# Dot products that take X from two PSUM banks in the last step, with one bank left for the jobs that VectorE empties there

## The chip, the cores and the metric

One NeuronCore of one Trainium2 chip runs the whole program. The metric is the device time of one execution in microseconds, as the median of several runs. TensorE (PE in the profile), VectorE (DVE), ScalarE (ACT) and GpSimd (POOL) have instruction queues of their own and meet only at semaphores; SyncE (SP) issues the plain DMAs, GpSimd issues the indirect ones.

## The reference, cut to what matters

Two layers run over 512 prompt rows and 8 sample rows, 1024 features wide. Each layer is a recurrent mixer, a layer norm, the expert layer below, a second norm and a gated embedding. The change touches the expert layer:

```python
def peer_ffn(x, w_q, subkeys, u_tab, v_tab):      # x: tokens x 1024
    # for each token and each of 8 heads: the 16 best of 128*128 experts
    expert = i1[...] * N_KEYS + i2[...]           # tokens x 8 x 16
    gate = softmax(best)
    act = gelu(einsum('thkd,td->thk', u_tab[expert], x))
    return einsum('thk,thkd->td', gate * act, v_tab[expert])
```

So each token has 128 experts, and each expert is one row of 1024 float32 of `u_tab` (a dot with the token's x) and one of `v_tab` (added to the token's sum). All of it is float32.

## The kernel before

The prompt is four tiles of 128 tokens (`X[:, 0:4, :]`, in SBUF), and the 8 sample tokens lie in `X[0:8, 4, :]`. For each tile and each expert slot j, one indirect DMA brings 128 rows of 4 KB (512 KB), one per token, into one of six buffers `GU` (from `u_tab`), and another into one of six buffers `GV` (from `v_tab`). A *row* of the schedule is such a pair. `ROWS` lists 1040 of them: four steps (two tiles each) of 256 rows, with 8 sample rows put in the middle of steps 1 and 3. Groups g = 0 to 7 are the prompt tiles of both layers in order; step 3, the last, is rows 776 to 1039: g = 6 (tile 2, rows 776 to 903), the sample rows 904 to 911, g = 7 (tile 3, rows 912 to 1039).

Every engine walks the same *ticks* t. At tick t VectorE runs `dot(t)` (multiply the fetched rows by X, sum along the row, line 1792; for a sample row line 1799, twice, on halves that TensorE broadcasts into PSUM), GpSimd issues the fetch of `GU` for row t + 6 and of `GV` for row t + 6 - 24 (line 1040), ScalarE makes a diagonal matrix of the weights for row t - 21 (line 1296), and TensorE multiplies it with `GV` of row t - 24 into the sum Y, two PSUM banks (line 854). The fetch of `GU` row i waits until dot i - 6 is done, that of `GV` row i until TensorE has used row i - 6. In steps 0 to 2 a quarter of the rows is added on VectorE in place of TensorE (`add_row`, line 1837); in step 3 that is so only in the last 24 rows.

Beside the rows runs paced work (`TICK` gives each stage its tick). In steps 0 to 2 it is the next half's mixer. In step 3 there is no mixer, only the embedding of the first two tiles (`EMBED` 2, ticks 801 to 869), of tile 2 and the sample (3, ticks 939 to 1008) and, after the last row, of tile 3 (4). Each of these does norms on VectorE, turns X into XT on TensorE, and then, four times for each tile, `pg` (16 records of TensorE, line 828, bank ring A) and `pp` (line 833, ring D); VectorE empties `pp` one tick later (line 1698). VectorE also searches the best experts of the next groups (`search`, lines 1703 to 1752) up to tick 886.

PSUM: three banks A for jobs that ScalarE empties (some by VectorE), two banks D for jobs that VectorE empties, `SCP` (one bank, mixer scores, not used in step 3), and Y (two banks). A job takes its ring's next bank and waits until the job two before it (three in ring A) is emptied. In step 3 the jobs of ring D are: `pp`, `et` (one job that turns the sample's expert numbers, tick 880) and `xb` (the sample's broadcast, two per sample row, ticks 904 to 911).

ScalarE at tick t does exps, gelus, the diagonal, `begin_sum` (line 1308, copies X to YS for groups that VectorE shares in) and then the paced work.

Of the kernel before, what the change touches and what calls it, by code (L numbers as in the profile page):

```python
# [4 lines left out]
D, T, NP, NS = 1024, 520, 512, 8  # L5
# [62 lines left out]
FIRST = {}  # L68
STEP_AT = []
# [39 lines left out]
def groups_before(v):  # L109
    return len({r[:2] for r in ROWS[:v]})  # L110


def tile_of(g):
    return (g // 2 % 2) * 2 + g % 2
# [11 lines left out]
LN_NO, X1_NO, X2_NO, X_NO = {}, {}, {}, {}  # L126
# [186 lines left out]
min_ready pexp_ready p_ready p_used sc_copied sct_ready km_ready s_ready z_ready sq_ready  # L313
rms_ready on_scaled on_ready mv_ready rstd_ready x1_ready x2_ready sg_used lb_ready small_init
u_used v_used v_added sum_begun idx_ready top_read gate_ready gelu_ready w_ready diag_ready y_read
sample_found sample_gate sample_known sample_idx sample_gelu sample_w""".split()
DMASIGNALS = "consts_loaded small_loaded lnp_loaded pt_loaded ss_loaded ss_stored y_stored".split()


def build(nc, x_in, wstream, ptab, small, lnp, lblog, st_in, consts, utab, vtab, y_out, st_p, st_s):  # L320
    fp32, i32, u32 = mybir.dt.float32, mybir.dt.int32, mybir.dt.uint32
    ALU = mybir.AluOpType
    ACT = mybir.ActivationFunctionType
    AX = mybir.AxisListType

    ctx = ExitStack()
    with ctx:
        def sb(name, *shape, dt=fp32):
            return ctx.enter_context(nc.sbuf_tensor(name, list(shape), dt))

        X = sb("X", 128, 5, D)
# [80 lines left out]
        WS8 = sb("WS8", 128, NS, NS)  # L412

        A = [ctx.enter_context(nc.psum_tensor(f"A{i}", [128, 512], fp32)) for i in range(3)]
        DB = [ctx.enter_context(nc.psum_tensor(f"D{i}", [128, 512], fp32)) for i in range(2)]
        SCP = ctx.enter_context(nc.psum_tensor("SCP", [128, 512], fp32))
        Y = ctx.enter_context(nc.psum_tensor("Y", [128, D], fp32))
        BANKS = {"A": A, "D": DB}
        SCSUM = SCP[SCROWS, 0:HP].rearrange("p (c j) -> p c j", j=CH)
        SCB = sb("SCB", 128, 2, CH, 2)  # L420

        sems = {n: ctx.enter_context(nc.semaphore(n)) for n in SIGNALS + DMASIGNALS}
        full = {r: ctx.enter_context(nc.semaphore(f"{r}_full")) for r in "AD"}
        free = {r: ctx.enter_context(nc.semaphore(f"{r}_free")) for r in "AD"}
# [14 lines left out]


        JOB, COUNT = {}, {"A": 0, "D": 0}
        ITEM, LAST_USE = {}, []

        def wait_full(eng, *name):
            ring, j = JOB[name]
            eng.wait_ge(full[ring], j + 1)
            return BANKS[ring][j % len(BANKS[ring])]

        def wait_emptied(eng, *name):
            ring, j = JOB[name]  # L450
# [28 lines left out]
        def heads_before(i):  # L479
            return HEADS[SEQ[i - 1]] if i else []  # L480
# [27 lines left out]
        def _(pe):  # L508
            def bank(ring, *name):
                j = COUNT[ring]  # L510
                JOB[name] = (ring, j)
                COUNT[ring] = j + 1
                n = len(BANKS[ring])
                if j >= n:
                    pe.wait_ge(free[ring], j - n + 1)
                return BANKS[ring][j % n]

            def done(last, *name):
                last.then_inc(full[JOB[name][0]], 1)
# [341 lines left out]
            for t in range(NTICK):  # L861
                if t < NROW and ROWS[t][0] == "s":
                    j = ROWS[t][2]
# [216 lines left out]
        def _(act):  # L1080
# [19 lines left out]
            def mixer(s):  # L1100
# [58 lines left out]
                def head_norms(heads):  # L1159
                    for hd in heads:  # L1160
                        rows, r = 96 if hd < 8 else 128, roots(hd)
                        b = wait_full(act, "ms", s, hd)
                        emptied(nc.scalar.activation(r[0:rows, 0:w], b[0:rows, 0:w], ACT.Ln,
                                                     bias=const("eps", rows)), "ms", s, hd)
                    act.drain()
                    for hd in heads:
                        rows, r = 96 if hd < 8 else 128, roots(hd)
                        nc.scalar.activation(r[0:rows, 0:w], r[0:rows, 0:w], ACT.Exp, scale=-0.5) \
                            .then_inc(sems["rms_ready"], 1)
# [12 lines left out]
                for i, f in enumerate(SEQ):  # L1182
# [28 lines left out]
                    if 1 <= i < 5:  # L1211
# [4 lines left out]
                        elif s:  # L1216
                            wait_full(act, "turn", s - 1, 3)
                        nc.scalar.activation(SCCOPY, SCP[SCROWS, 0:HP], ACT.Copy).then_inc(sems["sc_copied"], 1)
                    head_norms(heads_before(i))
# [67 lines left out]
            def diagonal(v):  # L1287
                kind, g, j = ROWS[v]
                if v not in DIAG_NO:
                    return  # L1290
                if j % TOPK == 0:
                    act.wait_ge(sems["w_ready"], PH * g + j // TOPK + 1)
                k = DIAG_NO[v]
                if k >= NDIAG:
                    act.wait_ge(sems["v_used"], PE_NO[DIAGONALS[k - NDIAG]])
                nc.scalar.activation(DIAG[:, k % NDIAG, :], ident, ACT.Copy, scale=WGT[:, g % 2, j:j + 1]) \  # L1296
                    .then_inc(sems["diag_ready"], 1)

            def begin_sum(t):

                if t < LAG + 1 or t - LAG - 1 >= NROW:
                    return
                v = t - LAG - 1
                kind, g, j = ROWS[v]
                if kind == "b" and j == 0 and g in SHARED:
                    if v:
                        act.wait_ge(sems["y_read"], groups_before(v))
                    nc.scalar.activation(YS[:, :], X[:, tile_of(g), :], ACT.Copy, scale=ALPHA) \
                        .then_inc(sems["sum_begun"], 1)

            def exps(t):
                for what in SEARCH.get(t - 3, []):
                    if what[0] == "s":
                        if what[3] == 3:
                            L, grp = what[1:3]
                            act.wait_ge(sems["sample_found"], 2 * L + grp + 1)
                            nc.scalar.activation(GQ[:, grp, :], GQ[:, grp, :], ACT.Exp) \
                                .then_inc(sems["sample_gate"], 1)
                    elif what[2] == 3:
                        gate(what[0], what[1])  # L1320

            def gate(g, h):
                act.wait_ge(sems["idx_ready"], PH * g + h + 1)
                p = GATE[:, g % 3, h * TOPK:(h + 1) * TOPK]
                nc.scalar.activation(p, p, ACT.Exp).then_inc(sems["gate_ready"], 1)

            def gelus(t):

                if 2 <= t <= NROW + 1:
                    kind, g, j = ROWS[t - 2]  # L1330
                    if kind == "b" and j % TOPK == TOPK - 1:
                        act.wait_ge(sems["u_used"], t - 1)
                        c = slice(j + 1 - TOPK, j + 1)
                        nc.scalar.activation(WGT[:, g % 2, c], SCORE[:, g % 2, c], ACT.Gelu) \
                            .then_inc(sems["gelu_ready"], 1)
                    if kind == "s" and j == NS - 1:
                        act.wait_ge(sems["u_used"], t - 1)
                        nc.scalar.activation(WS[:, :], SSC[:, :], ACT.Gelu).then_inc(sems["sample_gelu"], 1)
# [8 lines left out]
            for t in range(NTICK):  # L1347
                exps(t)
                gelus(t)
                if 0 <= t + AHEAD - LAG < NROW:  # L1350
                    diagonal(t + AHEAD - LAG)
                begin_sum(t)
                work.run(t)
            work.run()
            Paced(embedding(4)).run()
# [3 lines left out]
        def _(dve):  # L1359
            def emptied(ins, *name):  # L1360
                next_drained(*JOB[name])
                ins.then_inc(free[JOB[name][0]], 1)
# [424 lines left out]
            def dot(t):  # L1787
                kind, g, j = ROWS[t]
                u = GU[:, t % RU, :]
                dve.wait_ge(u_fetched[t % RU], 16 * (t // RU + 1))  # L1790
                if kind == "b":
                    nc.vector.scalar_tensor_tensor(out=u, in0=u, scalar=1.0, in1=X[:, tile_of(g), :], op0=ALU.mult,  # L1792
                                                   op1=ALU.mult, accum_out=SCORE[:, g % 2, j:j + 1]) \
                        .then_inc(sems["u_used"], 1)
                    return
                for half in range(2):
                    b = wait_full(dve, "xb", g, j, half)
                    uh = u[:, half * 512:(half + 1) * 512]
                    emptied(nc.vector.scalar_tensor_tensor(out=uh, in0=uh, scalar=1.0, in1=b[:, :], op0=ALU.mult,
                                                           op1=ALU.mult, accum_out=SSH[:, half, j:j + 1]),  # L1800
                            "xb", g, j, half)
                dve.drain()
                nc.vector.tensor_tensor(SSC[:, j:j + 1], SSH[:, 0, j:j + 1], SSH[:, 1, j:j + 1], ALU.add) \
                    .then_inc(sems["u_used"], 1)
# [230 lines left out]
```

## Time and profile before

| what | value |
|---|---|
| three runs | 3844.66, 3845.56 (median) and 3866.25 us |
| profiled execution | span 3851.6 us from the first to the last instruction; the page gives no further time for it |
| granted TensorE clock, mean over the span | 0.920 |
| busy share of the span | PE 84%, DVE 71%, ACT 25%, POOL 64% |
| DMA | 1269.90 MB, 1090.65 MB of it by the indirect fetches; mean 330 GB/s |

In the profile a row's idle time stands in brackets with what ended it. `issue` there means that the engine waited for nothing that the profile shows. POOL's rows of line 1040 are the time that GpSimd takes to issue one fetch, not the time of the transfer. All windows are in us from the span's start; the dots of step 3 run from 3005.3 to 3780.3, in eight windows named a to h below.

### The profile page before, as it was taken

The numbers are of one execution on the slowest core, as the hardware profiler recorded it, in microseconds if no ns is written. First come the engines' busy times: TensorE is split into PE (matmuls) and PEld (weight loads), VectorE is DVE, ScalarE is ACT, GpSimd is POOL, SyncE is SP. The second block draws the span as 40 slices with busy tenths as digits, with TensorE's granted clock in tenths as the row PEclk, the third lists the DMA queues.
The fourth block names the chain that finished last, engine by engine and source line by source line (L and its number), as shares of the span: only waits on it lengthen the run. The fifth ranks groups of instructions, "written<-read, shape, count | busy, mean of one in ns | idle before, by whom it ended". The sixth has DMA issues, their size and how long they took to land. (4 is left out here: it accounts for less than half of the span.)

```text
span 3851.6 us, 40057 instructions
## 1 busy us (share of the span) xinstructions
PE 3243.2 (84%) x12680; PEld 1885.7 (49%) x12680; DVE 2752.6 (71%) x6292; ACT 959.3 (25%) x1957; POOL 2446.7 (64%) x2164
## 2 busy tenths in 40 slices
PE   8897597899878799788788799999888779786877
PEld 7576364555445366344465256555556335222433
DVE  1636878887688987767678986788768878745443
ACT  2421122333122223223212222233311223112211
POOL 0002455777776656767776654777877677778773
PEclk9778898999989999988789999998999999999999
DMA  5025898999999899988999989999999999999996
GB/s 183 34 77 192 284 334 300 361 351 353 378 378 410 316 346 377 358 310 325 361 365 405 357 293 332 357 344 326 378 367 366 395 353 379 409 370 339 383 397 247
DMA packets 331042, 1269.90 MB, mean 330 GB/s; under 512 B 38336, under 2 KB 39616, under 8 KB 313808
## 3 DMA queue, kind: packets, MB, share of 16 engines
q0 software_dynamic: 299520, 1090.65, 75.7%
q1 hardware_dynamic: 31312, 176.67, 11.9%
q8 instruction: 104, 1.70, 0.2%
q14 instruction: 106, 0.87, 0.1%
HBM read 1259.74 MB, written 7.44 MB: 329 GB/s over the span
## 5 line engine op out<-in xcount | busy, mean ns | idle before, releaser
L854 PE MATMUL Y<-GV,DIAG 128*128 128x512 f32 x3296 | 1694.8, 649 | 396.3 <-DMA GV<-in_vtab,IDX 344.1
L1040 POOL DMA_INDIRECT GU<-in_utab,IDX x1024 | 1178.6, 1151 | 575.5 <-issue 270.0
L1040 POOL DMA_INDIRECT GV<-in_vtab,IDX x1024 | 1167.9, 1140 | 531.6 <-issue 252.4
L1792 DVE SCALAR_TENSOR_TENSOR GU<-GU,X 128x1024 f32<-128x1024 f32 x1024 | 1237.8, 1224 | 335.1 <-DMA GU<-in_utab,IDX 333.4
L854 PEld LDWEIGHTS Y<-GV,DIAG 128*128 128x128 f32 x3296 | 632.5, 204 | 1224.5 <-issue 960.4
L549 PE MATMUL A<-XT,WR 128*128 128x264 f32 (+1 forms) x2496 | 586.1, 392 | 27.7 <-issue 15.4
L549 PEld LDWEIGHTS A<-XT,WR 128*128 128x128 f32 x2496 | 486.7, 196 | 154.9 <-issue 81.6
L1296 ACT ACTIVATE DIAG<-C,WGT 128x128 f32<-128x128 f32 x824 | 298.1, 391 | 511.2 <-PE Y L854 312.7
L1837 DVE SCALAR_TENSOR_TENSOR YS<-GV,WGT,YS 128x1024 f32<-128x1024 f32 x200 | 258.8, 1294 | 44.9 <-DMA GV<-in_vtab,IDX 26.6
L768 PE MATMUL D<-WR,R 96*128 96x256 f32 (+3 forms) x800 | 191.3, 397 | 20.8 <-POOL R L1014 20.8
L768 PEld LDWEIGHTS D<-WR,R 96*128 96x128 f32 (+3 forms) x800 | 142.6, 180 | 77.0 <-POOL R L1014 22.7
L828 PE MATMUL A<-WR,XT 128*128 128x256 f32 (+1 forms) x640 | 148.4, 386 | 0.7 <-ACT XT L1088 0.7
L582 PE MATMUL A<-WR,XT 128*128 128x256 f32 (+1 forms) x640 | 143.9, 379 | 0.0
L828 PEld LDWEIGHTS A<-WR,XT 128*128 128x128 f32 (+1 forms) x640 | 110.8, 174 | 48.6 <-issue 20.1
L602 PE MATMUL SCP<-R,C 128*32 128x64 f32 (+3 forms) x512 | 99.2, 345 | 39.1 <-DVE R L1502 39.1
L582 PEld LDWEIGHTS A<-WR,XT 128*128 128x128 f32 (+1 forms) x640 | 108.1, 170 | 41.5 <-issue 15.3
L1007 POOL TENSOR_TENSOR RS<-R 96x256 f32<-96x256 f32 (+3 forms) x24 | 16.7, 696 | 159.9 <-DVE R L1589 126.7
L602 PEld LDWEIGHTS SCP<-R,C 128*32 128x32 f32 x512 | 52.3, 123 | 101.8 <-issue 53.0
L1663 DVE SCALAR_TENSOR_TENSOR X<-X,D 128x256 f32<-128x256 f32 (+1 forms) x40 | 16.7, 418 | 114.8 <-PE D L768 114.8
L1157 ACT ACTIVATE R<-R 128x1024 f32<-128x1024 f32 (+1 forms) x64 | 47.0, 734 | 190.6 <-DVE R L1491 190.4
L1706 DVE MAX8 VV<-R 128x8 f32<-128x128 f32 x272 | 66.3, 285 | 37.3 <-ACT R L1250 24.9
L1262 ACT ACTIVATE R<-A 128x256 f32<-128x256 f32 (+1 forms) x64 | 24.5, 387 | 265.7 <-PE A L549 265.7
(214 smaller groups left out, 2950.7 us busy)
## 6 DMA issues: line engine op xcount, KB each, us to landing
WR<-in_wstream SPq DMA_DIRECT2D x96, 1024.0 KB, 8.0
WR<-in_wstream SPq DMA_DIRECT2D x36, 1280.0 KB, 9.4
GU<-in_utab,IDX POOLq DMA_INDIRECT x1024, 7.0
GV<-in_vtab,IDX POOLq DMA_INDIRECT x1024, 7.0
R<-in_lnp SPq DMA_DIRECT2D x14, 512.0 KB, 8.9
SS<-in_st_in SPq DMA_DIRECT2D x12, 384.0 KB, 6.3
out_st_s<-SS SPq DMA_DIRECT2D x12, 384.0 KB, 6.7
WR<-in_wstream SPq DMA_DIRECT2D x16, 256.0 KB, 6.9
```

Source lines behind the costliest of these rows:

```text
L549: last = nc.tensor.matmul(b[:, 0:w], wv[:, k, c * 128:(c + 1) * 128], XT[:, k, 0:w], start=(k == 0), stop=(k == KT - 1))
L582: last = nc.tensor.matmul(b[rows, 0:256], XT[:, k, l * 128:l * 128 + WID[n]], wt[:, k, :], start=(k == 0), stop=(k == KT - 1))
L602: last = nc.tensor.matmul(SCSUM[:, :, 0:wd], C[:, at + 30 - 2 * i:at + 62 - 2 * i], P[:, step % 2, k, :, 0:wd], start=(step % 4 == 0 and k ...
L768: last = nc.tensor.matmul(b[0:WID[n], 0:256], OT[0:rows, hd, l * 128:l * 128 + WID[n]], wt[0:rows, hd, :], start=(hd == EARLY[0]), stop=(h ...
L828: last = nc.tensor.matmul(b[0:w, 0:256], XT[:, k, l * 128:l * 128 + w], wg[:, k, :], start=(k == 0), stop=(k == KT - 1))
L854: last = nc.tensor.matmul(Y[0:rows, c], scaled, GV[:, v % RV, c], start=(j == 0), stop=(j == end - 1))
L1040: pool.indirect_dma_start(ring[:, i % places, :], None, table, bass.IndirectOffsetOnAxis(ap=idx, axis=0)).then_inc(fetched[i % places], 16)
L1157: nc.scalar.activation(p, p, ACT.Exp).then_inc(sems["pexp_ready"], 1)
L1296: nc.scalar.activation(DIAG[:, k % NDIAG, :], ident, ACT.Copy, scale=WGT[:, g % 2, j:j + 1]) \
L1706: nc.vector.max(v, a)
L1792: nc.vector.scalar_tensor_tensor(out=u, in0=u, scalar=1.0, in1=X[:, tile_of(g), :], op0=ALU.mult, op1=ALU.mult, accum_out=SCORE[:, g % 2, ...
L1837: nc.vector.scalar_tensor_tensor(out=YS[:, :], in0=GV[:, v % RV, :], scalar=WGT[:, g % 2, j:j + 1], in1=YS[:, :], op0=ALU.mult, op1=ALU.ad ...
```

## The change

`D1` and `SCP` become one tensor `XP` of two banks next to each other (the mixers use its halves as before). In step 3 the prompt dots (g = 6 and 7) read X from `XP` in place of SBUF. ScalarE copies tile 2 into it at tick 774 and tile 3 at tick 906 (`copy_x`), and the first dot of each group waits for the copy. Since D1 is then taken, the jobs of ring D from `pp` of embedding 2 on, `et` of the second layer and `xb` of the second layer use D0 alone (`alone`), and each waits until the job just before it is emptied.

```diff
-        DB = [ctx.enter_context(nc.psum_tensor(f"D{i}", [128, 512], fp32)) for i in range(2)]
-        SCP = ctx.enter_context(nc.psum_tensor("SCP", [128, 512], fp32))
+        D0 = ctx.enter_context(nc.psum_tensor("D0", [128, 512], fp32))
+        XP = ctx.enter_context(nc.psum_tensor("XP", [128, D], fp32))
+        DB = [D0, XP[:, 0:512]]
+        SCP = XP[:, 512:D]
...
+        D1_LAST = []
+        def alone(name):
+            return name[0] == "pp" and name[1] >= 2 or name[0] in ("et", "xb") and name[1] == 1
+        def bank_of(ring, name, j):
+            return BANKS[ring][0 if alone(name) else j % len(BANKS[ring])]
...
             def bank(ring, *name):
...
-                n = len(BANKS[ring])
+                n = 1 if alone(name) else len(BANKS[ring])
+                if alone(name) and ring == "D" and not D1_LAST:
+                    D1_LAST.append(j)
...
                 if j >= n:
                     pe.wait_ge(free[ring], j - n + 1)
-                return BANKS[ring][j % n]
+                return bank_of(ring, name, j)
...
+            def copy_x(t):
+                if t == STEP_AT[3] - 2:
+                    act.wait_ge(sems["x1_ready"], X1_NO[3, 2])
+                    act.wait_ge(sems["sc_copied"], 16)
+                    act.wait_ge(free["D"], D1_LAST[0])
+                    wait_full(act, "turn", 3, 3)
+                    nc.scalar.activation(XP[:, :], X[:, 2, :], ACT.Copy).then_inc(sems["xp_ready"], 1)
+                if t == FIRST["s", 1] + 2:
+                    act.wait_ge(sems["u_used"], FIRST["s", 1])
+                    nc.scalar.activation(XP[:, :], X[:, 3, :], ACT.Copy).then_inc(sems["xp_ready"], 1)
...
                 begin_sum(t)
+                copy_x(t)
                 work.run(t)
...
                 if kind == "b":
-                    nc.vector.scalar_tensor_tensor(out=u, in0=u, scalar=1.0, in1=X[:, tile_of(g), :], op0=ALU.mult,
+                    x = X[:, tile_of(g), :]
+                    if g >= 6:
+                        x = XP[:, :]
+                        if j == 0:
+                            dve.wait_ge(sems["xp_ready"], g - 5)
+                    nc.vector.scalar_tensor_tensor(out=u, in0=u, scalar=1.0, in1=x, op0=ALU.mult,
                                                    op1=ALU.mult, accum_out=SCORE[:, g % 2, j:j + 1]) \
```

## Rows read from the trace of the kernel before

**Rows 1.** Groups of POOL's instructions in step 3: busy us, mean ns, idle before.

```profile
L1040 POOL DMA_INDIRECT GV<-in_vtab,IDX x257 | 286.5, 1115 | 93.1 <-issue 58.9 <-PE Y L854 34.2
L1040 POOL DMA_INDIRECT GU<-in_utab,IDX x253 | 282.2, 1116 | 91.1 <-issue 72.0 <-DVE GU L1792 11.5 <-DVE SSC L1803 7.6
```

**Rows 2.** Windows a to h: PE, PEld, DVE, ACT, POOL busy (count), clock, DMA share, GB/s.

```profile
3005.30:3104.00 98.70, 71.97 (x169) 28.99 (x167) 85.37 (x259) 25.91 (x59) 68.94 (x62) 0.93 0.99 378
3104.00:3202.40 98.40, 72.72 (x184) 32.35 (x184) 72.10 (x184) 25.78 (x54) 77.64 (x69) 0.98 0.97 357
3202.40:3296.20 93.80, 86.51 (x255) 47.65 (x256) 83.83 (x258) 29.59 (x58) 72.77 (x66) 1.00 1.01 391
3296.20:3386.00 89.80, 64.94 (x141) 23.30 (x140) 60.81 (x161) 14.45 (x38) 66.33 (x63) 0.90 1.03 411
3386.00:3430.60 44.60, 42.90 (x93) 15.96 (x92) 22.58 (x62) 6.02 (x16) 29.64 (x30) 1.00 0.94 348
3430.60:3573.40 142.80, 98.17 (x209) 32.09 (x208) 71.71 (x120) 24.68 (x57) 113.22 (x98) 0.96 0.96 355
3573.40:3718.80 145.40, 124.95 (x353) 58.46 (x352) 65.45 (x121) 27.77 (x65) 113.44 (x101) 0.96 1.00 384
3718.80:3780.30 61.50, 47.12 (x95) 16.38 (x93) 30.08 (x51) 8.54 (x22) 42.70 (x44) 0.97 1.03 409
```

**Rows 3.** Timeline of POOL in window f: start us, us.

```profile
3493.02 1.80 POOL L1040 DMA_INDIRECT GU<-in_utab,IDX  x1 [0.30 <-issue]
3495.13 0.94 POOL L1040 DMA_INDIRECT GV<-in_vtab,IDX  x1 [0.30 <-issue]
```

**Rows 4.** Timeline of DVE in the same place.

```profile
3492.78 1.23 DVE L1792 SCALAR_TENSOR_TENSOR GU<-GU,X 128x1024 f32<-128x1024 f32 x1 [2.11 <-DMA GU<-in_utab,IDX]
3495.88 1.23 DVE L1792 SCALAR_TENSOR_TENSOR GU<-GU,X 128x1024 f32<-128x1024 f32 x1 [1.86 <-DMA GU<-in_utab,IDX]
```

**Rows 5.** Timeline of DVE in window h.

```profile
3776.49 1.22 DVE L1792 SCALAR_TENSOR_TENSOR GU<-GU,X 128x1024 f32<-128x1024 f32 x1 [1.33 <-DMA GU<-in_utab,IDX]
3779.05 1.23 DVE L1792 SCALAR_TENSOR_TENSOR GU<-GU,X 128x1024 f32<-128x1024 f32 x1 [1.33 <-DMA GU<-in_utab,IDX]
```

**Rows 6.** Line 1799 (ns min/median/max); timeline around two instructions of line 1851.

```profile
L1799 DVE SCALAR_TENSOR_TENSOR GU<-GU,D x32: 679/686/689, 1653.1 to 3413.6; 128x512 f32<-128x512 f32 x32
...
3452.89 1.22 DVE L1851 SCALAR_TENSOR_TENSOR X<-X,Y 128x1024 f32<-128x1024 f32 x1 [2.15 <-PE Y L854]
3453.09 0.93 POOL L1040 DMA_INDIRECT GV<-in_vtab,IDXS  x1 [0.30 <-PE Y L854]
...
3475.58 1.21 DVE L1851 SCALAR_TENSOR_TENSOR X<-X,Y 8x1024 f32<-8x1024 f32 x1 [1.98 <-PE Y L854]
3475.95 3.93 POOL L1040 DMA_INDIRECT GV<-in_vtab,IDX  x1 [0.30 <-issue]
```

**Rows 7.** Timeline of PE and DVE at the first sample row (904).

```profile
3384.80 1.98 PE L866 MATMUL D<-X,C 8*128 8x512 f32 x4
3386.03 0.69 DVE L1799 SCALAR_TENSOR_TENSOR GU<-GU,D 128x512 f32<-128x512 f32 x1 [3.27 <-PE D L866]
3386.71 1.98 PE L854 MATMUL Y<-GV,DIAG 128*128 128x512 f32 x4
3388.63 1.98 PE L866 MATMUL D<-X,C 8*128 8x512 f32 x4
```

**Rows 8.** Line 1308 on ACT; timeline of ACT and DVE where step 3 begins.

```profile
L1308 ACT ACTIVATE YS<-X x7: 1041/1057/1059, 419.9 to 3476.8; 128x1024 f32<-128x1024 f32 x7
...
3008.44 0.39 ACT L1296 ACTIVATE DIAG<-C,WGT 128x128 f32<-128x128 f32 x1
3009.70 0.60 ACT L1250 ACTIVATE R<-A 128x512 f32<-128x512 f32 x1 [0.87 <-PE A L782]
3021.39 1.27 DVE L1792 SCALAR_TENSOR_TENSOR GU<-GU,X 128x1024 f32<-128x1024 f32 x1 [3.52 <-DMA GU<-in_utab,IDX]
```

**Rows 9.** Timeline of PE in the last embedding, between two `pp`.

```profile
3834.30 3.62 PE L828 MATMUL A<-WR,XT 128*128 128x256 f32 x16
```

More of the change, by code:

```diff
@@ L315 @@
 u_used v_used v_added sum_begun idx_ready top_read gate_ready gelu_ready w_ready diag_ready y_read
-sample_found sample_gate sample_known sample_idx sample_gelu sample_w""".split()
+xp_ready sample_found sample_gate sample_known sample_idx sample_gelu sample_w""".split()
 DMASIGNALS = "consts_loaded small_loaded lnp_loaded pt_loaded ss_loaded ss_stored y_stored".split()
@@ L446, in wait_full @@
             eng.wait_ge(full[ring], j + 1)
-            return BANKS[ring][j % len(BANKS[ring])]
+            return bank_of(ring, name, j)
         def wait_emptied(eng, *name):
@@ L512, in bank @@
                 COUNT[ring] = j + 1
-                n = len(BANKS[ring])
+                n = 1 if alone(name) else len(BANKS[ring])
+                if alone(name) and ring == "D" and not D1_LAST:
+                    D1_LAST.append(j)
+                assert not D1_LAST or alone(name) or ring == "A"
                 if j >= n:
                     pe.wait_ge(free[ring], j - n + 1)
-                return BANKS[ring][j % n]
+                return bank_of(ring, name, j)
             def done(last, *name):
```

## The prediction, made before the change was run

> **What bounds the kernel now.** The change reaches only step 3 (dots from 3005.3 to 3780.3, 775 us of the span of 3851.6), so I read that stretch alone. First the table of windows [rows 2], then POOL's groups [rows 1], the timeline where the rate is low [rows 3, 4] and where it is high [rows 5], and last the rows nearest to what the change adds [rows 6 to 9].
>
> In the windows look at GB/s. It tops out at 411 (window d), 409 in h; there a row takes 2.56 us (dots at 3776.49 and 3779.05 [rows 5]) and each dot waits for its fetch: the transfers are the limit. In b, e and f it is only 348 to 357. There look at POOL: busy time plus the 0.30 us that stands as `issue` before each fetch [rows 3] is 77.6 + 69 x 0.30 = 98.3 of 98.4 us in b, and 113.2 + 98 x 0.30 = 142.6 of 142.8 us in f [rows 2]. GpSimd never rests there, so issuing is the limit and not the transfer.
>
> Why is issuing slow? A fetch takes 0.94 us to issue alone, and 1.80 us when a dot is already running: the fetch of 3493.02 began 0.24 us into the dot of 3492.78, which ended at 3494.01, and the fetch ended at 3494.82, 0.81 us behind it; the fetch after it took 0.94 [rows 3, 4]. So a fetch that meets a dot waits for the dot's end. It also keeps meeting it: the next dot follows 3.10 us later (3495.88), where 2.56 would do. Over step 3 the mean fetch takes 1.115 us [rows 1], 0.177 more than alone: 510 x 0.177 = 90 us of GpSimd's time.
>
> **What the change does to the fetches.** The dot's second operand goes to PSUM. Does a fetch then still wait? The nearest row is the same kind of instruction with its second operand in PSUM: line 1851 at 3452.89 (128x1024, X from SBUF, Y from two PSUM banks) ran to 3454.11, and a fetch begun inside it at 3453.09 took 0.93 us [rows 6]; held, it would have taken 1.83. Against it stands one row: the fetch of 3475.95 began inside line 1851 on 8 partitions and took 3.93 us [rows 6]. It ended behind the two prompt dots that followed, so I put it down to those, but it is why the hold keeps a chance below. With no dot holding, a fetch takes 0.94 + 0.30 = 1.24 us of GpSimd, a row 2.48, which is under the transfers' 2.56: the transfers become the limit wherever VectorE and TensorE allow.
>
> The Trainium skill has a rule that speaks against this ("SBUF — State Buffer", section Who interferes with whom): a tensor_tensor with both inputs in SBUF was seen not to stall GpSimd's DMAs, because it takes only the shared read interface and the writing of descriptors needs the write interface. The 1.80 us above disagree for this indirect fetch. By that rule nothing would be gained, which is a case of the third rival.
>
> So each window shrinks to the transfers' time at 411 GB/s, unless an engine's own work is longer [rows 2]:
> - a: 98.7 x 378/411 = 90.8, up to 7.9 saved; VectorE has 85.4 of work in it
> - b: 98.4 x 357/411 = 85.5 (GpSimd 69 x 1.24 = 85.6); 12.8 saved
> - c: 93.8 x 391/411 = 89.2, up to 4.6; TensorE has 86.5, VectorE 83.8
> - d and h: at the limit already, 0
> - e: the sample rows, TensorE busy 42.9 of 44.6, 0
> - f: 142.8 x 355/411 = 123.3 (GpSimd 121.5); 19.5 saved
> - g: 145.4 x 384/411 = 135.8, up to 9.6; TensorE has 125.0
>
> I take b and f whole, 32.3, since d and h show that the limit is reached where nothing else is full, and half of a, c and g, 11, since there an engine is busy for nine tenths of the time and its work comes in clumps. Sum 43; both ends for the range are 32 and 54. Other VectorE instructions with two SBUF operands (the searches' 256-wide ones, the norms) still hold; 0 to 4 us of that, I take 2.
>
> **The dot itself.** Line 1799 takes 0.686 us for 512 elements with the operand in PSUM, the prompt dot 1.22 to 1.23 for 1024 in SBUF [rows 4, 6]: the difference, 0.54, is 512 more elements at the same pace as the first, so nothing is left for PSUM; line 1851's 1.22 with Y says the same. I take 0. The Trainium skill ("VectorE: DVE Perf Modes", section on the TRN2 errata) gives a PSUM source 120 cycles of fixed cost against 58, an estimate of 65 ns a dot; by it 256 dots would add 17 us to VectorE, of which only a and c could feel a part. The rows above show none of it.
>
> **One bank for ring D.** For a sample row TensorE now writes half 0, waits until VectorE has emptied it, and only then writes half 1. Half 0 is done about 0.99 after 3384.80 (half of 1.98), the dot on it begins at 3386.03, 0.24 later, and takes 0.69 + 0.08 for its accumulator's read; with some 0.1 back to TensorE that is 1.1 us that TensorE stands still, where today it goes on with half 1 at once [rows 7]. Behind it on TensorE stand half 1 and the sum of row t - 24, so a tick grows from 3.83 (3384.80 to 3388.63) to 4.9 us. Half 1 is emptied beside that sum (1.98), so no second wait. Eight ticks: 9 us, and on the path, because in e TensorE is the limit and the transfers, at 348 GB/s, already run dry. Bounds 5 (if the queue of fetches still has work) and 11.
>
> The `pp` jobs wait for the `pp` before, which is 16 other matmuls back: 3.62 us in the last embedding [rows 9], and about five ticks in step 3. VectorE needs well under 0.8 us to empty one (256 wide, where line 1799 takes 0.69 for 512 [rows 6]). I cost it at 0; uncovered, 20 jobs at 1.1 would be 22 us, but the 3.62 us would have to vanish for it. `et` is one job.
>
> **The copies.** Each is 1.06 us on ScalarE by line 1308 [rows 8]. The first stands behind the diagonal of 3008.44 in ScalarE's order, so it runs from 3008.83 to about 3009.9; the first dot began at 3005.3 and now waits for it, with all of VectorE's queue (the searches) behind it: 4.7 us. The next evacuation of scores (3009.70) moves by 0.2. But at 3021.39 VectorE waits 3.52 us for a fetch [rows 8], in a window whose transfers run on with a backlog, so most of the delay is slack; 0 to 4.7, I take 2. The second copy stands six ticks ahead of the dot that needs it, some 23 us at 3.83, and its own wait is for dots that are over by then: 0, and GpSimd and SP are not touched.
>
> **Sum.** 43 - 2 - 9 - 2 = 30 us off. The profiled span of 3851.6 would become 3821.6; it lies 6 us above the runs' median of 3845.56, and I take the difference over unchanged: 3815.5 us. A change of 1%, 38 us, is about what a measurement of this kernel can tell from none.
>
> **The rivals.**
> 1. *The limit is reached everywhere*: a, c and g too, and the copy's wait is slack. 54 - 5 to 9 = 45 to 49 off, 3798. For it: d holds 411 with VectorE busy for 60.8 of 89.8. Against: the 85.4 of 90.8 us that VectorE needs in a.
> 2. *The transfers are the bound even in b and f* (ends on the other side). The DMA share is 0.96 and 0.97 there, hardly less than the 1.03 of d; if the engines are that busy, what GpSimd wins is spent waiting for landings, and the single bank of the sample rows decides: 9 + 2 us on top, 3857 (3851 to 3861 by the bounds of the two). It decides once the gain is under 11. Against: the share stays near 1 while the rate falls by 14%, so it is a poor gauge of what could be moved, while a GpSimd without a gap is a plain one.
> 3. *The hold does not go away*, because it hangs on the dot's output or its first operand, as the 3.93 us would allow. Then fetches still take 1.8 us beside a dot, the gain is 0, and the time is 3857 as well. Against: 0.93 us at 3453.09.
> 4. *The dot from two banks is slower.* In a to d VectorE works 302 of 381 us, so 128 dots may grow by 0.6 us each before it is the bound; at twice the time (1.07 more) that half would take 58 us longer, the time about 3875. Against: lines 1799 and 1851.
>
> **How the numbers follow.** Forecast 0.57 (15 to 40 off), rival 1 0.23, rival 2 0.11, rival 3 0.05, rival 4 0.04. Faster by over 1%, under 3807: rival 1 and the top of the forecast, 0.28. Slower by over 1%: rival 4 and a little, 0.04. Between: 0.68. The range takes in rival 1 but for its tail, and the lower half of what rivals 2 and 3 give; rival 4, their upper half and the tail, some 0.16, stay outside: 3794 to 3856.
>
> **What the profile after would show.** POOL's groups in step 3 with a mean near 0.95 in place of 1.115; no fetch of 1.5 to 2 us beside a dot; windows b and f at 400 GB/s or more, rows there 2.56 to 2.65 us apart; dots of 1.22 us; sample rows 4.9 us apart, with TensorE waiting for VectorE before half 1; one wait of some 4 us for ScalarE before the first dot. I am wrong if the fetches are short and the rate stays at 355 (rival 2), if they stay long (rival 3), if the dots take over 1.4 us (rival 4), or if the half with the searches speeds up as much as the other (rival 1).

## The result, and the profile after

The changed kernel takes 3834.66 us (median of 20 runs, 3822.14 to 3855.13), the kernel before 3854.95 in the 20 runs beside them: a ratio of 0.9948, 95% interval 0.9934 to 0.9962, or 20 us (15 to 25) off. That is faster beyond doubt, and still less than the 1% that the prediction took as the least that a measurement tells from none. The predicted 3815.5 was worked out from a median of three runs, 3845.56, that lies 9 us under the median of the 20 runs beside the changed kernel; the gain itself was put at 30. So of the 19 us between 3815.5 and 3834.66 some 9 are that base and 10 the gain. The gain lies in the forecast's 15 to 40, the time only in the wider range of 3794 to 3856.

The profiled spans are 3851.6 and 3822.8, 28.8 us apart. When row 760 begins, ahead of anything that the change touches, the execution after is already 5.8 us early (2946.4 against 2952.2), so some 23 us of the difference belong to the change. GpSimd's groups in step 3 (busy us, mean ns, idle before) stand against [rows 1]:

```profile
L1054 POOL DMA_INDIRECT GV<-in_vtab,IDX x256 | 242.4, 947 | 118.6 <-issue 61.1 <-PE Y L868 56.3 <-DVE GU L1824 1.2
L1054 POOL DMA_INDIRECT GU<-in_utab,IDX x251 | 237.1, 945 | 126.1 <-issue 57.3 <-DVE GU L1824 47.5 <-DVE SSC L1835 21.4
```

A fetch takes 0.946 us in the mean where it took 1.115, and GpSimd now waits for row buffers (`PE Y`, `DVE GU`) for over 100 us where that was 46. The windows a to h, cut at the same rows, stand against [rows 2]:

```profile
3004.10:3096.80 92.70, 68.45 (x148) 26.32 (x147) 84.62 (x257) 24.97 (x56) 56.57 (x61) 0.91 0.99 380
3096.80:3184.70 87.90, 72.27 (x188) 32.28 (x187) 70.89 (x183) 25.65 (x54) 66.88 (x70) 1.00 1.03 410
3184.70:3276.80 92.10, 85.81 (x252) 48.17 (x252) 83.05 (x258) 29.61 (x58) 59.51 (x64) 0.98 1.00 384
3276.80:3366.70 89.90, 62.27 (x138) 22.30 (x138) 60.46 (x161) 15.13 (x39) 60.24 (x64) 0.94 1.03 411
3366.70:3429.90 63.20, 56.40 (x91) 18.88 (x92) 22.55 (x62) 5.96 (x16) 24.63 (x27) 0.78 0.70 241
3429.90:3554.10 124.20, 95.08 (x212) 31.33 (x211) 71.19 (x119) 24.96 (x58) 93.81 (x100) 1.00 1.03 410
3554.10:3690.50 136.40, 123.16 (x353) 57.88 (x353) 64.91 (x121) 27.78 (x65) 91.58 (x98) 0.97 1.03 411
3690.50:3750.60 60.10, 45.78 (x94) 15.58 (x92) 29.98 (x51) 8.54 (x22) 40.07 (x44) 1.00 1.03 409
```

Read the first number behind the window's bounds and the last of the line. Windows b, f and g now run at 410 to 411 GB/s; the stretches are shorter by 6.0 (a), 10.5 (b), 1.7 (c), -0.1 (d), 18.6 (f), 9.0 (g) and 1.4 us (h), 47.1 together. Against that, window e, with the sample rows, is 18.6 us longer, its rate is 241 GB/s and its clock 0.78.

Where the timeline of [rows 3, 4] showed a fetch held beside a dot, the two lines of a dot and two fetches that begin inside dots now read:

```profile
3492.76 1.22 DVE L1824 SCALAR_TENSOR_TENSOR GU<-GU,XP 128x1024 f32<-128x1024 f32 x1 [2.75 <-DMA GU<-in_utab,IDX]
...
3495.55 1.15 DVE L1824 SCALAR_TENSOR_TENSOR GU<-GU,XP 128x1024 f32<-128x1024 f32 x1
```

```profile
3493.62 0.94 POOL L1054 DMA_INDIRECT GU<-in_utab,IDX  x1 [0.30 <-issue]
...
3496.11 0.94 POOL L1054 DMA_INDIRECT GU<-in_utab,IDX  x1 [0.30 <-issue]
```

Both fetches began under a running dot (0.86 and 0.56 us in) and took what a fetch takes alone. Counted over step 3, 215 fetches after began inside a dot, and none took more than 0.99 us. Before, 92 began 0.1 to 1.0 us into a dot; they took 1.04 us or more, and 87 of them ended 0.79 to 0.83 us behind that dot's end, however far into it they began. The dots are no longer than before, 1.215 us in the mean over 256 (1.223).

The sample rows of [rows 7], TensorE's timeline at the first of them and farther on:

```profile
3365.51 1.12 PE L880 MATMUL D<-X,C 8*128 8x512 f32 x2
3367.49 1.12 PE L880 MATMUL D<-X,C 8*128 8x512 f32 x2 [0.86 <-DVE GU L1831]
3368.54 1.98 PE L868 MATMUL Y<-GV,DIAG 128*128 128x512 f32 x4
3370.45 1.12 PE L880 MATMUL D<-X,C 8*128 8x512 f32 x2
...
3401.06 3.62 PE L868 MATMUL Y<-GV,DIAG 128*128 128x512 f32 x4
```

The first tick is the predicted one: half 0, a wait of 0.86 us for VectorE, half 1, the sum, 4.94 us from 3365.51 to 3370.45. Later the same sum takes 3.62 us, not 1.98. From 3374 to 3418 the granted clock goes to and fro between 1.00 and 0.50, the 2.4 and the 1.2 GHz level:

```profile
3366.70:3374.00 7.30, 5.65 (x11) 1.85 (x12) 2.66 (x8) 0.64 (x2) 3.02 (x4) 1.00 1.03 409
3374.00:3414.00 40.00, 34.85 (x48) 10.16 (x46) 9.38 (x33) 2.01 (x5) 11.27 (x12) 0.70 0.59 192
```

In the kernel before, the eight sample rows (3386.0 to 3414.4) take 28.4 us at a clock of 1.00; after, 48.6 at 0.75. Of these 20.2 us, 8 x 1.11 = 8.9 are the longer tick, and the other 11.3 are what is left for the lower clock. TensorE's own rows agree: it is idle for 6.8 us (8 x 0.86) and busy for 41.8 instead of 28.4. The run e5 below, whose sample rows are as after, repeats the 48.5 us and the steps of the clock.

Last, the first copy, against [rows 8], on ACT and on DVE:

```profile
3002.96 1.02 ACT L1332 ACTIVATE XP<-X 128x1024 f32<-128x1024 f32 x1
...
3004.08 1.22 DVE L1824 SCALAR_TENSOR_TENSOR GU<-GU,XP 128x1024 f32<-128x1024 f32 x1 [4.15 <-ACT XP L1332]
...
3020.97 1.22 DVE L1824 SCALAR_TENSOR_TENSOR GU<-GU,XP 128x1024 f32<-128x1024 f32 x1
```

The first dot waits 4.15 us, rows 760 to 776 take 57.7 us instead of 53.1, and rows 777 to 780 then take 9.9 instead of 15.3: the waits for fetches that followed (3.52 us at 3021.39 [rows 8]) are gone.

### The profile page after: what moved, and what is told of

The parts are those of the page before. It is cut to its first block and busy times, and to the rows that moved or that the text cites. A ratio compares the mean times of both kernels' runs of the same rounds, so it can differ in the third digit from the quotient of the medians.

```text
span 3822.8 us, 40063 instructions
## 1 busy us (share of the span) xinstructions
PE 3243.2 (85%) x12680; PEld 1884.7 (49%) x12680; DVE 2750.8 (72%) x6292; ACT 961.6 (25%) x1959; POOL 2380.2 (62%) x2164
## 5 line engine op out<-in xcount | busy, mean ns | idle before, releaser
L1054 POOL DMA_INDIRECT GU<-in_utab,IDX x1024 | 1134.4, 1108 | 597.6 <-issue 258.5
L1054 POOL DMA_INDIRECT GV<-in_vtab,IDX x1024 | 1141.1, 1114 | 547.8 <-issue 256.8
L1824 DVE SCALAR_TENSOR_TENSOR GU<-GU,X 128x1024 f32<-128x1024 f32 x768 | 929.0, 1225 | 139.8 <-DMA GU<-in_utab,IDX 138.2
L1824 DVE SCALAR_TENSOR_TENSOR GU<-GU,XP 128x1024 f32<-128x1024 f32 x256 | 306.8, 1215 | 153.2 <-DMA GU<-in_utab,IDX 148.7
L616 PE MATMUL XP<-R,C 128*32 128x64 f32 (+3 forms) x512 | 97.4, 341 | 40.3 <-DVE R L1529 40.3
L596 PEld LDWEIGHTS A<-WR,XT 128*128 128x128 f32 (+1 forms) x640 | 108.1, 170 | 41.5 <-issue 15.3
L782 PE MATMUL XP<-WR,R 96*128 96x256 f32 (+3 forms) x400 | 94.7, 392 | 11.1 <-POOL R L1028 11.1
L616 PEld LDWEIGHTS XP<-R,C 128*32 128x32 f32 x512 | 51.8, 122 | 103.4 <-issue 54.3
L782 PE MATMUL D<-WR,R 96*128 96x256 f32 (+3 forms) x400 | 97.1, 400 | 2.4 <-POOL R L1028 2.4
```

Of the source, the lines that this page charges most:

```text
L596: last = nc.tensor.matmul(b[rows, 0:256], XT[:, k, l * 128:l * 128 + WID[n]], wt[:, k, :], start=(k == 0), stop=(k == KT - 1))
L616: last = nc.tensor.matmul(SCSUM[:, :, 0:wd], C[:, at + 30 - 2 * i:at + 62 - 2 * i], P[:, step % 2, k, :, 0:wd], start=(step % 4 == 0 and k ...
L782: last = nc.tensor.matmul(b[0:WID[n], 0:256], OT[0:rows, hd, l * 128:l * 128 + WID[n]], wt[0:rows, hd, :], start=(hd == EARLY[0]), stop=(h ...
L1054: pool.indirect_dma_start(ring[:, i % places, :], None, table, bass.IndirectOffsetOnAxis(ap=idx, axis=0)).then_inc(fetched[i % places], 16)
```

## The experiments

None of these kernels leaves out computation; e4, e8 and e10 add matmuls, and e7 loads, whose results nobody reads. Times of sample rows are from the start of the dot of row 904 to that of row 912.

**e1: the single bank alone.** X is read from SBUF again and nothing is copied; the banks stay as after.

```diff
-                copy_x(t)
...
-                    if g >= 6:
-                        x = XP[:, :]
-                        if j == 0:
-                            dve.wait_ge(sems["xp_ready"], g - 5)
```

> The kernel of after with the dots reading X from SBUF again and no copies: only the single bank for VectorE's jobs in step 3 is left. Theory (the single bank costs some 20 us in the sample rows, by TensorE's wait and by a lower granted clock that follows from it, and nothing elsewhere): rows 904 to 911 take about 48 us instead of 28, the time is 15 to 20 us above before, ratio 1.004 to 1.005; fetches are held as in before (mean 1.11 us). Rival (the single bank costs only the wait, 9 us, and the rest of the loss in the sample rows comes from the copies or from the dots in PSUM): 37 us for those rows, ratio 1.002.

Measured: 3880.35 us, 1.0063 of before (1.0042 to 1.0084), 24 us slower. The sample rows take 51.3 us at a clock of 0.70, 23 more than before; rows 776 to 904 take 384.2 us there and 380.7 before. The single bank takes its price in these eight rows, without any dot from PSUM; the expected 48 us and 1.004 to 1.005 were somewhat low. (In the profile rows 920 to 968 give 8 us back, which the medians don't show.)

**e2: the dots from PSUM, two banks for ring D.** In step 3 ring A, which has three banks, keeps A0 and A1, and A2 goes to ring D.

```diff
+        TWO, TWO_COUNT, TWO_BANKS = {}, {"A": 0, "D": 0}, {"A": [A[0], A[1]], "D": [D0, A[2]]}
...
-            return name[0] == "pp" and name[1] >= 2 or name[0] in ("et", "xb") and name[1] == 1
+            return name[0] in ("pp", "pg", "x2t") and name[1] >= 2 or name[0] in ("et", "xb") and name[1] == 1
...
+                    n = 2 if TWO[name] else 1
```

> The kernel of after with two banks for VectorE's jobs in step 3 again: ring A gives its third bank away there and keeps two. Theory: the sample rows take 28 us again, TensorE's granted clock stays at its upper level through them, the rest of step 3 is as in after; 20 us under after, 35 to 45 us under before, ratio about 0.989 to 0.991. Rival (the sample rows' loss is made good later, since fetches that wait there are only put off): the same time as after, ratio 0.995. A third possibility, that ring A misses its third bank, would show as waits of TensorE for ScalarE in the embeddings.

Measured: 3810.86 us, 0.9892 of before (0.9861 to 0.9924), 42 to 46 us off by the ratio and by the medians. The window of the sample rows:

```profile
3366.40:3394.80 28.40, 28.40 (x61) 9.87 (x60) 12.79 (x43) 2.48 (x7) 14.87 (x16) 1.00 0.98 378
```

The 28.4 us and the clock of 1.00 are back, and rows 776 to 1040 take 726.1 us (775.0 before, 746.5 after). The missing third bank of ring A shows nowhere. So the change is the sum of two parts: the dots give some 44 us, the bank takes 20 to 24; the ratios of e1 and e2 multiplied give 0.9954, and the changed kernel has 0.9948. This version beats both kernels: its interval lies wholly below that of the changed one (0.9934 to 0.9962).

**e5: the dot's operands exchanged.** X from PSUM is the first operand, the fetched row from SBUF the second.

```diff
+                    p, q = (x, u) if g >= 6 else (u, x)
-                    nc.vector.scalar_tensor_tensor(out=u, in0=u, scalar=1.0, in1=x, op0=ALU.mult,
+                    nc.vector.scalar_tensor_tensor(out=u, in0=p, scalar=1.0, in1=q, op0=ALU.mult,
```

> The kernel of after with the two operands of the prompt dots of step 3 exchanged: X from PSUM is the first, the fetched row in SBUF the second. Theory (a fetch is held by a VectorE instruction whose two inputs both lie in SBUF): no fetch is held, mean 0.95 us, rows as in after. Rival (it is held by whatever reads its second input from SBUF): the holds come back, mean 1.1 us in step 3, the rows of the second half 2.9 us apart as in before.

Measured in one run: 3829.33 us, and the fetches' groups:

```profile
L1054 POOL DMA_INDIRECT GV<-in_vtab,IDX x261 | 247.0, 946 | 121.9 <-issue 61.2 <-PE Y L868 58.8 <-DVE GU L1825 1.8
L1054 POOL DMA_INDIRECT GU<-in_utab,IDX x253 | 239.5, 947 | 128.8 <-issue 57.7 <-DVE GU L1825 49.7 <-DVE SSC L1836 21.4
```

In either place one operand in PSUM is enough. The output and one input lie in SBUF in every one of these dots, so the hold belongs to two inputs from SBUF, not to the output alone (rival 3) and not to the second operand as such. Whether the output in SBUF has a part in it beside the two inputs, no run here parts. It isn't a matter of the dots only: in the changed kernel the norm's `TENSOR_TENSOR`, with both inputs in SBUF, still holds a fetch. These are the rows of POOL and of DVE:

```profile
3102.67 1.69 POOL L1054 DMA_INDIRECT GV<-in_vtab,IDX  x1 [0.30 <-issue]
...
3102.32 1.23 DVE L1411 TENSOR_TENSOR X<-X,R 128x1024 f32<-128x1024 f32 x1
```

The fetch began 0.35 us into it and ended 0.81 us behind its end, as beside a dot before. Such instructions are few: all that the fetches of step 3 take beyond 0.94 us comes to some 3 us after, and to 91 before.

**e6: the first copy ten ticks earlier** (on e2).

```diff
-                if t == STEP_AT[3] - 2:
+                if t == STEP_AT[3] - 12:
```

> The kernel with two banks, with the first copy of X ten ticks earlier in ScalarE's order, so that the first dot of step 3 needn't wait for it. Theory (the wait of 4.6 us before the first dot is slack, since the dots after it wait for fetches anyway): row 776 starts 4 to 5 us earlier against row 760, and from row 780 on nothing has changed, within 1 us. Rival (the delay is carried through): 4 us less at every row up to the end.

Measured in one run: 3806.2 us; span 3804.3 against e2's 3805.1. Rows 760 to 776 take 53.3 us again (57.6 in e2), and rows 777 to 780 take 15.7 again (10.3). Row 780 comes no sooner, 73.4 us after row 760 against 72.4, and the last row no sooner either, 783.2 us after it against 782.5. The wait for the copy was slack.

**e7: 8.4 MB more, in plain loads** (on e2). Eight loads of 1 MB each, one after another on SP's queue, into part of R.

```diff
+            for k in range(8):
+                if k:
+                    sp.wait_ge(sems["extra_loaded"], 16 * k)
+                sp.dma_start(R[:, 2112:4160], wstream[1, k, :, 0:2048]).then_inc(sems["extra_loaded"], 16)
```

> The kernel with two banks, with eight plain loads of 1 MB each more in step 3, one after the other, from SyncE into a part of SBUF that is not used there (after the outputs of the first embedding, from some 3290 us on); nobody reads them. Theory (once no fetch is held the transfers are the limit, at some 410 GB/s): 8.4 MB cost 8.4/0.410 = 20 us, less what fits into the sample rows, where the rate is lower: 15 to 20 us more than with two banks, in the rows from 888 on. Rival (the fetches' issue or their latency is the limit, with the transfers at a rate that could rise): 0 to 5 us, and a rate above 415 GB/s in these windows.

Measured in one run: 3825.41 us, span 3823.6, 18.5 above e2's. Rows 872 to 904 take it (expected from 888 on): 108.5 us instead of 89.4, in two windows (rows 872 to 888, 888 to 904):

```profile
3272.70:3325.40 52.70, 31.69 (x71) 10.96 (x69) 41.73 (x126) 7.80 (x20) 32.21 (x34) 0.87 1.02 415
3325.40:3381.20 55.80, 38.34 (x64) 13.64 (x64) 23.29 (x48) 7.92 (x19) 28.41 (x31) 0.79 1.02 413
```

The rate stays at 413 to 415 GB/s and the time grows by nearly what 8.4 MB take at it (20 us). Some 411 to 415 GB/s is thus the ceiling of these transfers; asking for more did not raise it.

**e3 and e9: the waits covered by another order.** Half 0, half of the sum, half 1, other half of the sum; e3 with the single bank, e9 with the two of e2.

```diff
+                    if half == 0 and between:
+                        between()
...
+                    spread_x(0)
+                    if ROWS[t][1] == 1:
+                        accumulate(t - LAG, lambda: spread_x(1))
```

> The kernel of after, one bank as there, with TensorE's order in the sample rows changed: first half of the sample's broadcast, first half of the sum, second half of the broadcast, second half of the sum, so that the wait for VectorE lies beside the sum. Theory: about 0.1 to 0.2 us of wait is left at each half, the rows take 29 to 32 us, the granted clock stays up, ratio 0.989 to 0.992, near the kernel with two banks. Rival (something else than this wait makes the sample rows long): they stay above 40 us, ratio 0.995.

> The kernel with two banks, with TensorE's order in the sample rows as in the interleaved kernel (half of the broadcast, half of the sum, in turn). With two banks no half waits for VectorE. The interleaved kernel with one bank showed TensorE without idle rows and a granted clock of 0.50 all through. Theory (the single bank's wait, however short, brings the clock down): without it the clock stays at its upper level and the eight rows take 30 to 34 us. Rival (the order brings it down: the turns between work on 8 and on 128 partitions thin out the work): 0.50 again and 55 to 60 us, though nothing waits.

**e4, e8 and e10: the waits filled** (single bank, order as after). Between the halves TensorE does a matmul into the idle bank A0: in e4 one more broadcast, on 8 partitions, in e8 one of the constant `dmat` on 128 partitions, in e10 that twice. The edit of e8:

```diff
+                        if ROWS[t][1] == 1 and half == 0:
+                            if j == 0:
+                                pe.wait_ge(free["A"], COUNT["A"])
+                            nc.tensor.matmul(A[0][:, :], ident, const("dmat"), start=True, stop=True)
```

> The kernel of after, one bank as there, with one more TensorE instruction of the size of a half broadcast between the two halves (8 in all, into a bank of ring A that is idle there; nobody reads it). It parts the wait from the clock: the wait for VectorE remains but TensorE works through it. Theory (half of the loss in the sample rows is the clock, which fell because of the gaps): the granted clock stays at its upper level, a sample row takes 5.0 us, the eight 40 us instead of 48.5; 8 us under after, ratio about 0.993. Rival (the clock fell for another reason, or costs nothing): 48 us or more, ratio 0.995.

> As the kernel with the filler between the two halves of the sample's broadcast, but the filler runs on 128 partitions (a constant 128x128 against 128x512) in place of 8; nobody reads its result. The filler on 8 partitions left TensorE without idle time in the rows and yet its granted clock fell to half. Theory (what kept the clock up before was the sum's work on 128 partitions, which the single bank spreads out; work on 8 partitions doesn't replace it): the granted clock stays at its upper level through the sample rows, a row takes 5.0 to 5.2 us, the eight 40 to 42 us in place of 48.5 (after) and 56.6 (filler on 8). Rival (the wait at the semaphore itself brings the clock down): it falls again, 48 us or more.

> One bank, with two fillers on 128 partitions between the halves in place of one (16 more instructions in all; nobody reads them). Theory (the clock goes by how much work on 128 partitions there is): it stays at its upper level, a row takes 5.9 to 6.0 us, the eight 47 to 48 us. Rival (it goes by something else): it falls again, as with one filler, and the eight take 55 us or more.

Measured, the stretch of the eight sample rows, and the time of the whole kernel (median, and its ratio to the runs of before beside it, with the interval):

| kernel | sample rows, us | TensorE busy, us | granted clock | GB/s | time, us |
|---|---|---|---|---|---|
| before | 28.4 | 28.4 | 1.00 | 375 | 3854.95 (beside after) |
| e2, two banks | 28.4 | 28.4 | 1.00 | 378 | 3810.86, 0.9892 (0.9861 to 0.9924) |
| after | 48.6 | 41.8 | 0.75 | 227 | 3834.66, 0.9948 (0.9934 to 0.9962) |
| e1, one bank alone | 51.3 | 44.6 | 0.70 | 217 | 3880.35, 1.0063 (1.0042 to 1.0084) |
| e4, filled on 8 partitions | 56.6 | 56.6 | 0.63 | 201 | 3839.11, 0.9952 (0.9931 to 0.9972) |
| e8, filled on 128 | 46.8 | 46.8 | 0.82 | 238 | 3830.91, 0.9938 (0.9921 to 0.9954) |
| e10, filled on 128 twice | 45.3 | 45.3 | 1.00 | 253 | 3809.02 (one run) |
| e3, one bank interleaved | 58.9 | 58.9 | 0.52 | 194 | 3840.85, 0.9961 (0.9938 to 0.9983) |
| e9, two banks interleaved | 57.1 | 57.1 | 0.54 | 200 | 3844.79 (one run) |

The first theory of the clock was that TensorE's idle 0.86 us a tick bring it down. In e3 and e4 TensorE has no idle time in these rows, and the clock is lower than after (0.52 and 0.63): the theory fell. So did e3's forecast of 29 to 32 us. TensorE's timelines of e3, of e9 and of e10, where each matmul instruction of 512 columns stands as two records:

```profile
3387.46 2.08 PE L868 MATMUL Y<-GV,DIAG 128*128 128x512 f32 x2
3389.46 2.07 PE L883 MATMUL D<-X,C 8*128 8x512 f32 x2
3391.46 2.08 PE L868 MATMUL Y<-GV,DIAG 128*128 128x512 f32 x2
```

```profile
3377.34 1.12 PE L876 MATMUL Y<-GV,DIAG 128*128 128x512 f32 x2
3378.40 1.12 PE L891 MATMUL A<-X,C 8*128 8x512 f32 x2
3379.45 2.02 PE L876 MATMUL Y<-GV,DIAG 128*128 128x512 f32 x2
```

```profile
3370.21 1.98 PE L868 MATMUL Y<-GV,DIAG 128*128 128x512 f32 x4
3372.12 1.12 PE L880 MATMUL D<-X,C 8*128 8x512 f32 x2
3373.17 1.98 PE L887 MATMUL A<-C 128*128 128x512 f32 x4
3375.09 1.12 PE L880 MATMUL D<-X,C 8*128 8x512 f32 x2
```

In e3 the rows follow each other with no gap, and two records of the sum take 2.08 us, where two at full clock take 1.02 to 1.12; the clock stays at 0.50, the 1.2 GHz level, for 61 us on end. In e9, which has no single bank, it is at 0.50 from 3379.5 for 58 us, and no half waits: the order alone does it, as its rival had it. What is put in the gap matters: a broadcast on 8 partitions (e4) leaves the clock lower than after, one matmul on 128 partitions (e8) leaves it at 0.50 for some 17 us where after has some 27, and two (e10) for none. So e8's theory failed (46.8 us for 40 to 42, and the clock fell), and in e10 the clock stayed at 1.00 as forecast (45.3 us for 47 to 48). Of the two ways in which the single bank costs, the longer tick (8.9 us after, more where it is filled) is in every kernel with one bank and the order of after, and the clock's part follows from what TensorE does in and around the wait: the clock falls without any standing still (e3, e4, e9). e10 buys little in the sample rows, 45.3 us, since its tick is 5.9 us at full clock; its whole-kernel time is no proof of more, for its execution was 14.4 us earlier at row 760 than the one before; from there to the end it takes 869.4 us, where after takes 876.4 and e2 857.2.

What the chip goes by stays open. Window h after has TensorE busy for 45.8 of 60.1 us and keeps 1.00, e3 has it busy throughout and doesn't, and turns of two and two records fall where the same matmuls in turns of four and four (e2) don't; these kernels don't single out one quantity.

## Why the prediction was right, and where it was off

**The hold** was read rightly, at the size of the nearest row: 0.94 us beside a dot, as the 0.93 at 3453.09 had it [rows 6]. The 3.93 us that stood against it [rows 6] fit too: that fetch ended at 3479.88, 0.81 us behind the second of the two dots from SBUF that followed:

```profile
3476.72 1.21 DVE L1792 SCALAR_TENSOR_TENSOR GU<-GU,X 128x1024 f32<-128x1024 f32 x1
...
3477.86 1.21 DVE L1792 SCALAR_TENSOR_TENSOR GU<-GU,X 128x1024 f32<-128x1024 f32 x1
```

Rival 3 is out (the groups after, e5). The sentence of the Trainium skill ("SBUF — State Buffer", Who interferes with whom) that a tensor_tensor was not seen to stall a DMA, with a reason that the Trainium skill itself calls inferred, does not hold for these indirect fetches: the `TENSOR_TENSOR` at 3102.32 held one to 1.69 us. The same section of the Trainium skill also says that an instruction with two SBUF inputs contends with a GpSimd instruction that reads SBUF, and one with at most one such input, outside its two-port modes, does not; a fetch reads its row numbers (`IDX`) from SBUF, and with these sentences the traces agree (1.115 us in the mean before, 0.946 after). The prediction drew on the first alone.

**The fetches' gain** was put at 43 less 2 for other holders, and came to 47.1, or 42.5 without the 4.6 us that only undo the first copy's wait ahead of 3004.1. By windows: b 10.5 for 12.8 and f 18.6 for 19.5; g gave all of its 9.0 where I took half of 9.6; a and c gave 1.4 (6.0 less 4.6) and 1.7 where I took 4 and 2.3. So the halves were a fair middle by luck, for the one reason given for them, an engine at nine tenths, holds in all three windows: TensorE's 123 of 136 us in g left room for the whole gain. What parts a and c from g are GpSimd's waits for buffers that VectorE's dots free (us in total, times, longest), in a and in c:

```profile
POOL GU L1054 <- DVE GU L1824: 16.6, 13, 2.6
...
POOL GU L1054 <- DVE GU L1824: 15.6, 14, 2.8
```

In g they come to 3.9 us, and a and c stay at 380 and 384 GB/s. That VectorE's other work there sets this is read from the waits; no run moved that work. e7 confirms the limit that all this stops at. Rival 1 was thus right in g, and on the copy's wait; rival 2's first half, that b and f are bound by transfers anyway, is out, with b and f at 410 GB/s. (That GpSimd never rests, as the prediction says of b, e and f, holds for b and f; in e its rows fill 29.64 + 30 x 0.30 = 38.6 of 44.6 us [rows 2].)

**The dots** cost nothing, as lines 1799 and 1851 said, and rival 4 is out: 1.215 us in the mean.

**The copies** were put at 2; the first dot's delay was 4.6 us for the predicted 4.7, and e6 shows a price of 0. The `pp` and `et` jobs on one bank show next to no cost: the tail behind the last row takes 72.2 us for 71.3, and 71.7 in e1, and rows 776 to 904 take 362.7 us for 360.8 with two banks (e2).

**The sample rows** are the term that was mis-sized: "a tick grows from 3.83 (3384.80 to 3388.63) to 4.9 us ... Eight ticks: 9 us", with 11 as the upper bound. The first tick measured 4.94, so the working of the wait was right, and 8 x 1.11 = 8.9 us too (0.86 of each 1.11 is idle time); but the rows were priced at the clock that they had before. The lower clock adds 11.3, 20.2 in all (23 in e1). e2 shows that about all of it lies on the path. With 42 and 0 for the others and 20 for this term the sum gives 22 off, against some 23 in the profile and 20 in the runs. That is also the half of rival 2 that came true: the single bank does decide how much is left, though not the sign.

## What to carry to other kernels

Where GpSimd issues indirect fetches beside long VectorE instructions with both inputs in SBUF, compare the fetch's duration alone and beside one; an input in PSUM frees the fetch, and it pays as far as the transfers' own limit, stretch by stretch. Before a PSUM bank is taken from a ring, look for the consumer that alternates on it tick by tick, and take it from a ring with a bank to spare. When an edit stretches or reorders TensorE's work, price the stretch at the lower clock as well, for the time lost to the clock here was more than the wait itself.

## What the runs showed of the hardware that was not expected

- Filling TensorE's idle time can slow it: with matmuls on 8 partitions in the gap (e4) the sample rows took 56.6 us for 48.6, at a granted clock of 0.63 for 0.75, with TensorE busy throughout.
- Two matmul records on 8 partitions taking turns with two on 128 ran at the 1.2 GHz level for about 60 us on end (e3, e9), the same matmuls in turns of four and four at 2.4 GHz (before, e2).
- A fetch that begins inside a VectorE instruction of 1024 elements with both inputs in SBUF ends some 0.81 us behind that instruction's end (before, 87 of the 92 fetches that began 0.1 to 1.0 us into a dot), so it is held the longer the earlier it begins.
- A dot of 1024 elements is as fast with either operand in PSUM (1.22 us after, 1.23 in e5) as with both in SBUF (1.22 to 1.23).
